# Norm squares from transposed x, two packed first transfers and more warm-up products in a hybrid attention layer

## The chip, the cores and the metric

The kernel runs on one Trainium2 chip, on 8 cores that run the same program on different data and do not talk to each other. The metric is the device time in microseconds (us) of the slowest core, as the median of several executions. The profile is one execution taken by the hardware profiler; its times count from the start of each core's span. The engines are TensorE (PE, its weight loads PEld), VectorE (DVE), ScalarE (ACT), GpSimd (POOL), and SyncE (SP), which here only issues transfers.

## What is computed

One residual layer on x of 1024 rows and 1024 columns, in float32:

```python
xn = rms_norm(x, norm_pre_g[l])
proj = jnp.einsum("bsd,dp->bsp", xn, w_in[l])
(h, b_gate, c_gate, z_conv, q, k, v, z_attn, q_idx, k_idx, w_idx) = jnp.split(proj, split_idx, axis=-1)
y_conv = short_conv_mixer(h, b_gate, c_gate, conv_w[l]) * jax.nn.silu(z_conv)
...
o = sparse_indexed_attention(q, k, v, q_idx, k_idx, w_idx, pos, top_k)
y_attn = o.reshape(B, S, D_ATTN) * jax.nn.silu(z_attn)
y = jnp.einsum("bsm,md->bsd", jnp.concatenate([y_conv, y_attn], axis=-1), w_out[l])
x = x + rms_norm(y, norm_post_g[l])
```

`rms_norm` divides each row by the root of the mean of its squares and multiplies by a gain. An indexer of 4 heads scores all keys for each query; the 256 best keys are kept and 8 heads attend to them.

## The kernel before, in words

Each core owns 128 rows of the output, but computes the keys (K), the values (V) and the indexer's keys for all 1024 rows. Precision comes from split operands: a float32 value is rounded to a high part by ScalarE (`xh`, `whi`), the rest is formed by VectorE or GpSimd (`xl`, `wlo`), and one product becomes three on TensorE (lines 546 to 548). x arrives transposed, as eight blocks `xT[k]` of 128 columns by 1024 rows; the weights arrive as 40 units of 512 KB. The row norm is not applied to x: it is divided out of the products later.

Every engine has one program written out by hand, and semaphores order them. In the opening stage:

- SP issues its transfers in a fixed order (lines 377 to 402): two halves of x block 0, the gains, the first half of the indexer key weights, 256 columns of weight unit 0, x block 1, the rest of unit 0, blocks 2 and 3, and so on to block 7; then the 8 tiles of x by rows (`rows`, line 391, 512 KB each); then the indexer query weights `iqraw` (line 393); then units 2 to 5 and small tables.
- ScalarE (lines 818 to 878) rounds each block as it lands (lines 829, 839, 844), rounds the weights, then squares the 8 row tiles with a running sum per row (line 851), takes the root (line 854), loads another function table, and rounds the indexer query weights (line 858).
- VectorE (from line 984) forms `xl` (line 990), waits for the root, takes its reciprocal `rstd` (line 1008), and forms the rest of the indexer query weights `iql` (line 1011).
- GpSimd forms `wlo` for units 0 and 1 (lines 476 and 473), both halves of unit 2 (lines 500 and 502), then waits for the indexer keys (`ki_lo`) before it goes on with units 3 to 9.
- TensorE does 11 warm-up products on the identity (line 560); then, for each block k from 0 to 7, four products for the indexer keys (lines 569 and 570) and twelve for the first half of K (line 546 to 548): 16 products of 512 columns a block. This is the **k loop**. After it come eight transposes that spread `rstd` over a bank (line 589), which ScalarE copies to `rbc` (line 862); 24 products of 260 columns for the indexer queries, which use the bank of that copy and need `iql`; parts of the second half of K; and the indexer's logits (lines 647 and 648).

VectorE then builds the scores and searches for the threshold of the 256 best keys by bisection (lines 1121 to 1168), with ScalarE counting one half; TensorE meanwhile computes V. The `bias` of that search starts the attention. Later stages hold attention, gates and the output product.

```python
for k in range(KB):
    if k % 4 == 0:
        pe.wait_ge(S["wi_lo"], k // 4 + 1)
    for n in range(2):
        pe.wait_ge(S["x_lo"], 2 * k + n + 1 if k < 2 else k + 3)
...
pe.wait_ge(S["rstd_ready"], 1)
...
pe.wait_ge(S["rbc_ready"], 1)
for k in range(KB):
    if k % 4 == 0:
        pe.wait_ge(S["iqw_lo"], k // 4 + 1)
```

Of the kernel before, what the change touches and what calls it, by code (L numbers as in the profile page):

```python
# [30 lines left out]
P = 128  # L31
# [7 lines left out]
IH = 4  # L39
# [21 lines left out]
WARM_UP = 11  # L61
# [19 lines left out]
FIRST = 2 * P  # L81

# [42 lines left out]
def build(nc, t_in, out):  # L125
# [16 lines left out]
    with ctx:  # L142
# [3 lines left out]
        xraw, _, _ = place("xraw", [P, KB, SEQ], F32, o_xl)  # L146
# [5 lines left out]
        rows = [place(f"rows{t}", [P, DM], F32, (o_KH if t < 4 else o_KL) + 4 * DM * (t % 4))[0] for t in range(TILES)]  # L152
# [26 lines left out]
        x_first, _, _ = place("x_first", [P, SEQ], F32, o_kd)  # L179
# [8 lines left out]
        def small(name, n):  # L188
# [20 lines left out]
        kiraw, _, e = place("kiraw", [P, KB, HD], F32, e)  # L209
# [50 lines left out]
            w_hi w_lo v_w_hi xg_ready row_squares first_hi first_lo std_ready rstd_ready  # L260
# [6 lines left out]
        row_loaded = [sem(f"row_loaded{t}") for t in range(TILES)]  # L267
        first_loaded = sem("first_loaded")
        x_loaded = [sem(f"x_loaded{k}") for k in range(KB)]
        x_first_loaded = [sem(f"x_first_loaded{n}") for n in range(2)]  # L270
        ki_w_loaded = [sem(f"ki_w_loaded{a}") for a in range(2)]
# [13 lines left out]
        def v_psum(t):  # L285
            return pb[V_BANK[t]].rearrange("p (a d) -> p a d", d=HD)

# [74 lines left out]
        def _(sp):  # L362
# [9 lines left out]
            def load_x(k):  # L372
                sp.dma_start(xraw[:, k, :], t_in["xT"][k]).then_inc(x_loaded[k], 16)  # L373

            with nc.allow_non_contiguous_dma(reason="small tables"):

                sp.dma_start(x_first[:, 0:HALF], t_in["xT"][0][:, 0:HALF]).then_inc(x_first_loaded[0], 16)
                sp.dma_start(gp[:], t_in["gains"]).then_inc(S["gp_loaded"], 16)
                sp.dma_start(kiraw[:, 0:4, :], t_in["w_ki"][:, 0:4, :]).then_inc(ki_w_loaded[0], 16)
                sp.dma_start(x_first[:, HALF:SEQ], t_in["xT"][0][:, HALF:SEQ]).then_inc(x_first_loaded[1], 16)  # L380
                sp.dma_start(wraw[:, 0, 0:FIRST], t_in["units"][0][:, 0:FIRST]).then_inc(first_loaded, 16)
# [4 lines left out]
                sp.dma_start(kiraw[:, 4:8, :], t_in["w_ki"][:, 4:8, :]).then_inc(ki_w_loaded[1], 16)  # L386
# [3 lines left out]
                for t in range(TILES):  # L390
                    sp.dma_start(rows[t][:], t_in["x_rows"][t * P:(t + 1) * P, :]).then_inc(row_loaded[t], 16)  # L391
# [5 lines left out]
                load_unit(3)  # L397
                sp.dma_start(cosq[:], t_in["rot_own"][0]).then_inc(S["rope_loaded"], 16)
# [62 lines left out]
        def _(pool):  # L461
# [42 lines left out]
            pool.wait_ge(S["ki_lo"], 2)  # L504
            for n in range(3, 10):
                split_unit(n)
# [35 lines left out]
        def _(pe):  # L542
# [16 lines left out]
            for _ in range(WARM_UP):  # L559
                mm(pb[7][:, 0:P], ident[:], ident[:], start=True, stop=True)  # L560
# [246 lines left out]
        def _(act):  # L807
# [11 lines left out]
            act.wait_ge(S["gp_loaded"], 16)  # L819
            def round_ki(a):  # L820
                act.wait_ge(ki_w_loaded[a], 16)
                A(wi2[:, 4 * a:4 * a + 4, 0:HD], kiraw[:, 4 * a:4 * a + 4, :], ACT.Copy).then_inc(S["wi_hi"], 1)

            for k in range(KB):
                if k == 0:
                    for n in range(2):
                        cols = slice(n * HALF, (n + 1) * HALF)
                        act.wait_ge(x_first_loaded[n], 16)
                        A(xh[:, 0, cols], x_first[:, cols], ACT.Copy, scale=gp[:, 0:1]).then_inc(S["x_hi"], 1)
                        if n == 0:  # L830
                            round_ki(0)

                    act.wait_ge(first_loaded, 16)
                    A(whi[:, 0, 0:FIRST], wraw[:, 0, 0:FIRST], ACT.Copy).then_inc(S["first_hi"], 1)
                if k == 1:
                    act.wait_ge(x_loaded[1], 16)
                    for n in range(2):
                        cols = slice(n * HALF, (n + 1) * HALF)
                        A(xh[:, 1, cols], xraw[:, 1, cols], ACT.Copy, scale=gp[:, 1:2]).then_inc(S["x_hi"], 1)
                    act.wait_ge(*unit_arrived(0))  # L840
                    A(whi[:, 0, FIRST:], wraw[:, 0, FIRST:], ACT.Copy).then_inc(S["w_hi"], 1)
                if k >= 2:
                    act.wait_ge(x_loaded[k], 16)
                    A(xh[:, k, :], xraw[:, k, :], ACT.Copy, scale=gp[:, k:k + 1]).then_inc(S["x_hi"], 1)  # L844
                if k == 3:
                    round_ki(1)
                    round_unit(1)
# [4 lines left out]
            act.wait_ge(S["consts_ready"], 1)  # L852
            act.wait_ge(S["row_squares"], TILES)
            A(stdT[:], ssT[:], ACT.Sqrt, bias=eps[:], scale=1.0 / DM).then_inc(S["std_ready"], 1)
            nc.scalar.preload_act_table(ACT.Exp)
            def round_iq(a):
# [462 lines left out]
```

## Time and profile before

| what | us |
|---|---|
| median of 3 runs (lowest to highest) | 200.81 (199.91 to 201.74) |
| the profiled execution, device time | 200.74 |
| its span on the slowest core (core 0) | 198.9 |
| spans of the eight cores | 196.4 to 198.9 |
| TensorE busy on core 0 | 182.9 (92% of the span) |
| VectorE, ScalarE, GpSimd busy | 130.4, 124.9, 121.9 |

A span runs from the first to the last instruction of a core; the device time also holds what lies around it (1.84 us in the profiled execution). "Busy" is the time in which an engine had an instruction running. The granted clock is the share of TensorE's full speed that it was allowed to run at.

### The profile page before, as it was taken

What the parts mean: (1) busy time and instruction counts of PE and PEld (TensorE: products, weight loads), DVE (VectorE), ACT (ScalarE), POOL (GpSimd) and SP (SyncE); (2) the same over time, 40 slices, a digit from 0 to 9 for tenths busy, and PEclk for the clock granted to TensorE, in tenths of its full rate; (3) what the DMA queues carried; (4) which work ended last, traced back from release to release, by engine and by line L of the source; (5) the groups of instructions that cost most, each with busy time, mean ns of one, the idle gap of its engine ahead of it and who ended that gap; (6) DMA issues with size and microseconds to landing.
All of it is one profiled execution on the core that took longest, in us unless ns stands there. A gap on an engine that the chain in (4) does not pass through costs nothing.

```text
span 198.9 us, 2796 instructions; the slowest of 8 cores (196.4 to 198.9 us)
## 1 busy us (share of the span) xinstructions
PE 182.9 (92%) x952; PEld 151.5 (76%) x952; DVE 130.4 (66%) x321; ACT 124.9 (63%) x211; POOL 121.9 (61%) x67
## 2 busy tenths in 40 slices
PE   6699999969899999999999999997999789889980
PEld 6378888857688888888888889996787577768860
DVE  0444810169947875998699999897584754794434
ACT  3476767887545736445576677662689787966550
POOL 1034000032197698793920899997999989996910
PEclk9879999999999999999999999999999999999997
DMA  4899999993827684965237179844866256383002
GB/s 105 218 333 330 340 331 332 308 311 77 233 35 210 170 227 100 306 95 129 116 54 189 79 229 318 278 141 128 289 210 216 99 213 189 143 301 109 0 0 105
DMA packets 13726, 37.77 MB, mean 190 GB/s; under 512 B 2176, under 2 KB 4608, under 8 KB 13712
## 3 DMA queue, kind: packets, MB, share of 16 engines
q1 hardware_dynamic: 13568, 37.34, 61.1%
q10 hardware_dynamic: 144, 0.26, 0.3%
q8 instruction: 7, 0.11, 0.2%
q14 instruction: 7, 0.06, 0.1%
HBM read 34.38 MB, written 0.52 MB: 175 GB/s over the span
## 4 chain that ended last, share of the span: by engine, by line
PE 58%; DVE 11%; DMA 11%; SPq 9%; issue 5%; ACT 4%; DVEq 0%; ACTq 0%
PE banks L546 14%; PE banks L548 14%; PE banks L547 14%; DMA iqraw<-w_iq 11%; PE banks L621 7%; SPq L391 4%; PE banks L756 3%; PE banks L780 2%; PE banks L767 2%; SPq L373 2%; DVE Pr L1196 2%; ACT PT L956 2%; PE banks L647 1%; DVE Kf L1018 1%; PE banks L648 1%
## 5 line engine op out<-in xcount | busy, mean ns | idle before, releaser
L473 POOL TENSOR_TENSOR wlo<-wraw,whi 128x1024 fp32r<-128x1024 f32 x25 | 59.4, 2401 | 18.5 <-ACT whi L816 9.0
L816 ACT ACTIVATE whi<-wraw 128x1024 fp32r<-128x1024 f32 x23 | 23.8, 1053 | 7.6 <-DMA wraw<-units 7.4
L546 PE MATMUL banks<-whi,xh 128*128 128x512 f32 x72 | 28.2, 392 | 0.0
L548 PE MATMUL banks<-whi,xl 128*128 128x512 f32 x72 | 28.1, 390 | 0.0
L547 PE MATMUL banks<-wlo,xh 128*128 128x512 f32 x72 | 28.0, 389 | 0.0
L546 PE MATMUL banks<-xh,whi 128*128 128x512 f32 x64 | 25.8, 403 | 0.1
L547 PE MATMUL banks<-xl,whi 128*128 128x512 f32 x64 | 25.4, 397 | 0.0
L548 PE MATMUL banks<-xh,wlo 128*128 128x512 f32 x64 | 25.4, 397 | 0.0
L913 ACT ACTIVATE junk_high<-key,cand 128x512 bf16<-128x512 int16 x16 | 11.5, 721 | 10.3 <-DVE cand L1149 10.3
L913 ACT ACTIVATE junk_low<-key,cand 128x512 bf16<-128x512 f32 x16 | 11.6, 722 | 9.0 <-DVE cand L1149 7.5
L494 POOL TENSOR_SCALAR KH<-Kf 128x1024 fp32r<-128x1024 f32 x4 | 11.1, 2774 | 9.1 <-DMA Kf<-rotG 9.1
L548 PEld LDWEIGHTS banks<-whi,xl 128*128 128x128 f32 x72 | 13.5, 188 | 2.8
L547 PEld LDWEIGHTS banks<-wlo,xh 128*128 128x128 f32 x72 | 13.5, 188 | 2.8
L546 PEld LDWEIGHTS banks<-whi,xh 128*128 128x128 f32 x72 | 13.5, 188 | 2.7
L500 POOL TENSOR_TENSOR wlo<-wraw,whi 128x512 fp32r<-128x512 f32 x1 | 1.4, 1352 | 23.1 <-ACT whi L813 23.1
L546 PEld LDWEIGHTS banks<-xh,whi 128*128 128x128 f32 x64 | 12.4, 194 | 3.6 <-DVE wlo L1000 0.8
L1196 DVE CUSTOM_DVE_ANT_0 Pr<-banks,bias 128x1024 f32<-128x1024 f32 x8 | 9.7, 1222 | 8.3 <-PE banks L756 7.0
L1206 DVE TENSOR_TENSOR PT<-banks,PT 128x1024 fp32r<-128x1024 f32 x8 | 9.8, 1224 | 7.0 <-ACT PT L956 7.0
L548 PEld LDWEIGHTS banks<-xh,wlo 128*128 128x128 f32 x64 | 12.3, 192 | 2.7
L547 PEld LDWEIGHTS banks<-xl,whi 128*128 128x128 f32 x64 | 12.3, 192 | 2.5
L990 DVE SCALAR_TENSOR_TENSOR xl<-xraw,gp,xh 128x1024 fp32r<-128x1024 f32 (+1 forms) x8 | 9.3, 1169 | 6.7 <-ACT xh L844 5.1
L473 POOL TENSOR_TENSOR more_lo<-more_raw,more_hi 128x1024 fp32r<-128x1024 f32 x5 | 12.8, 2578 | 0.0
(205 smaller groups left out, 444.7 us busy)
## 6 DMA issues: line engine op xcount, KB each, us to landing
wraw<-units SPq DMA_DIRECT2D x30, 512.0 KB, 4.5
rows<-x_rows SPq DMA_DIRECT2D x8, 512.0 KB, 18.8
xraw<-xT SPq DMA_DIRECT2D x7, 512.0 KB, 11.8
more_raw<-units SPq DMA_DIRECT2D x5, 512.0 KB, 4.2
whi_raw<-units SPq DMA_DIRECT2D x4, 512.0 KB, 6.0
iqraw<-w_iq SPq DMA_DIRECT2D x2, 520.0 KB, 20.5
adm<-admit SPq DMA_DIRECT2D x2, 512.0 KB, 5.6
xg<-own_T SPq DMA_DIRECT2D x1, 520.0 KB, 7.0
```

Source lines behind the costliest of these rows:

```text
L391: sp.dma_start(rows[t][:], t_in["x_rows"][t * P:(t + 1) * P, :]).then_inc(row_loaded[t], 16)
L473: g.tensor_tensor(unit_lo(n), unit_raw(n), unit_hi(n).bitcast(F32), ALU.subtract).then_inc(S["w_lo"], 1)
L494: g.tensor_scalar(KH[:, b, :], Kf[:, b, :], 1.0, None, ALU.mult).then_inc(S["k_hi"], 1)
L546: mm(acc, lh, rh, start=first, stop=False)
L547: mm(acc, lh, rl_, start=False, stop=False)
L548: return mm(acc, ll, rh, start=False, stop=last)
L621: i = mm(pb[CONV_BANK[b] + cb][:, 0:OWN], unit_raw(n)[:, cols], xg[:, k, :], start=(k == 0), stop=(k == KB - 1))
L816: A(unit_hi(n), unit_raw(n), ACT.Copy).then_inc(S["v_w_hi"] if n in V_UNITS else S["w_hi"], 1)
L913: A(junk_of(step)[:, HALF:SEQ], src, ACT.Sign, scale=-1.0, bias=cand[:], accum_out=below[:]).then_inc(S["below_ready"], 1)
L990: return V.scalar_tensor_tensor(xl[:, k, cols], raw, gp[:, k:k + 1], xh[:, k, cols].bitcast(F32), ALU.mult, ALU.subtract)
L1196: V.tensor_tensor_reduce(Pr[:, a % 3, :], banks[:, b0:b0 + 2, :].rearrange("p b s -> p (b s)"), bias[:], -SCALE, BIG, ALU.add, ALU.min, nm ...
L1206: V.tensor_tensor(PT[:, a % 2, :, 1, :], banks[:, 2:4, :].rearrange("p b (j s) -> p (b j) s", s=P), PT[:, a % 2, :, 0, :].bitcast(F32), AL ...
```

## The change

x by rows is no longer loaded. ScalarE squares the transposed blocks in place, two blocks behind the rounding; VectorE adds the squares of blocks 0 and 2 to 7 to those of block 1 (`squares`); TensorE, after the four indexer products of block 6, waits for the last of these sums and multiplies each of the eight 128-row tiles with a column of ones, which gives the sums of squares by row. ScalarE takes the root from that, after the roundings of the indexer query weights and of units 2, 3 and 4, which now stand ahead of it. GpSimd splits units 3 and 4 before it waits for `ki_lo`. The first five transfers become two (`first_a`: gains, first half of block 0, first half of the indexer key weights; `first_b`: second half of block 0, 256 columns of unit 0). The gains for a later use are loaded again, after unit 3. Block buffers lie where the row tiles were. The residual rows `xr` come from an input of their own. Warm-up products go from 11 to 14, and 3 more stand between the two indexer pairs of block 0.

```diff
-WARM_UP = 11
+WARM_UP = 14
+FILL = 3
+GAIN_A, X_A, KI_A = slice(0, KB), slice(KB, KB + HALF), slice(KB + HALF, KB + HALF + 4 * HD)
+X_B, W_B = slice(0, HALF), slice(HALF, HALF + FIRST)
...
-        xraw, _, _ = place("xraw", [P, KB, SEQ], F32, o_xl)
-        rows = [place(f"rows{t}", [P, DM], F32, (o_KH if t < 4 else o_KL) + 4 * DM * (t % 4))[0] for t in range(TILES)]
+        xraw = [place(f"xraw{k}", [P, SEQ], F32, (o_KH if k < 4 else o_KL) + 4 * SEQ * (k % 4))[0] for k in range(KB)]
+        squares = xraw[1]
...
-                sp.dma_start(x_first[:, 0:HALF], t_in["xT"][0][:, 0:HALF]).then_inc(x_first_loaded[0], 16)
-                sp.dma_start(gp[:], t_in["gains"]).then_inc(S["gp_loaded"], 16)
-                sp.dma_start(kiraw[:, 0:4, :], t_in["w_ki"][:, 0:4, :]).then_inc(ki_w_loaded[0], 16)
-                sp.dma_start(x_first[:, HALF:SEQ], t_in["xT"][0][:, HALF:SEQ]).then_inc(x_first_loaded[1], 16)
-                sp.dma_start(wraw[:, 0, 0:FIRST], t_in["units"][0][:, 0:FIRST]).then_inc(first_loaded, 16)
+                sp.dma_start(first_a[:], t_in["first_a"]).then_inc(first_loaded[0], 16)
+                sp.dma_start(first_b[:], t_in["first_b"]).then_inc(first_loaded[1], 16)
...
-                for t in range(TILES):
-                    sp.dma_start(rows[t][:], t_in["x_rows"][t * P:(t + 1) * P, :]).then_inc(row_loaded[t], 16)
...
                 load_unit(3)
+                sp.dma_start(gp[:], t_in["gains"]).then_inc(S["gp_loaded"], 16)
...
-            pool.wait_ge(S["ki_lo"], 2)
             for n in range(3, 10):
+                if n == RING:
+                    pool.wait_ge(S["ki_lo"], 2)
                 split_unit(n)
...
+                    if k == n == 0:
+                        warm(FILL)
+                if k == KB - 2:
+                    pe.wait_ge(S["x_summed"], KB)
+                    for t in range(TILES):
+                        i = mm(pb[2][:, t:t + 1], squares[:, t * P:(t + 1) * P], ones[:, 0:1], start=True, stop=True)
+                    i.then_inc(S["norm_psum"], 1)
...
+            def square_x(k):
+                act.wait_ge(S["x_lo"], 2 if k == 0 else 4 if k == 1 else k + 3)
+                for part in (first_a[:, X_A], first_b[:, X_B]) if k == 0 else (xraw[k][:],):
+                    A(part, part, ACT.Square).then_inc(S["x_squares"], 1)
...
-            for t in range(TILES):
-                act.wait_ge(row_loaded[t], 16)
-                A(rows[t][:], rows[t][:], ACT.Square, accum_out=ssT[:, t:t + 1]).then_inc(S["row_squares"], 1)
+                    square_x(k - 2)
+            square_x(KB - 2)
+            square_x(KB - 1)
+            for a in range(2):
+                act.wait_ge(iq_w_loaded[a], 16)
+                A(iqh[:, 4 * a:4 * a + 4, :], iqraw[:, 4 * a:4 * a + 4, :], ACT.Copy).then_inc(S["iqw_hi"], 1)
+            for n in (2, 3, 4):
+                round_unit(n)
+            act.wait_ge(S["norm_psum"], 1)
+            A(stdT[:], pb[2][:, 0:TILES], ACT.Sqrt, bias=eps[:], scale=1.0 / DM).then_inc(S["std_ready"], 1)
             nc.scalar.preload_act_table(ACT.Exp)
...
+            def add_squares(k):
+                if k == 1:
+                    dve.wait_ge(S["x_squares"], 3)
+                    for n, part in enumerate((first_a[:, X_A], first_b[:, X_B])):
+                        cols = slice(n * HALF, (n + 1) * HALF)
+                        V.tensor_tensor(squares[:, cols], squares[:, cols], part, ALU.add).then_inc(S["x_summed"], 1)
+                else:
+                    dve.wait_ge(S["x_squares"], k + 2)
+                    dve.wait_ge(S["x_summed"], k)
+                    V.tensor_tensor(squares[:], squares[:], xraw[k][:], ALU.add).then_inc(S["x_summed"], 1)
...
+                if k >= 4:
+                    add_squares(k - 3)
+            for k in range(KB - 3, KB):
+                add_squares(k)
             for a in range(2):
                 dve.wait_ge(S["iqw_hi"], a + 1)
...
-                        sp.dma_start(xr[:], t_in["x_rows"][SEQ - P:SEQ, :]).then_inc(S["xr_loaded"], 16)
+                        sp.dma_start(xr[:], t_in["x_own"]).then_inc(S["xr_loaded"], 16)
```

## Rows read from the trace of the kernel before

**Rows 1.** The cores: span and mean granted TensorE clock of each.

```profile
core 0: 198.9 us, clock 0.985
```

**Rows 2.** Chain that ended last, core 0: start us, us, what.

```profile
19.45 21.53 DMA iqraw<-w_iq
41.01 1.07 ACT iqh L858
...
43.27 1.28 DVE Kf L1018 x2
```

**Rows 3.** Timeline of PE, core 0: start, us, instruction [idle before <-releaser].

```profile
1.52 4.55 PE L560 MATMUL banks<-ident 128*128 128x128 f32 x22 [1.52 <-POOL ident L468]
7.03 0.50 PE L569 MATMUL banks<-xh,wi 128*128 128x512 f32 x1 [0.96 <-DVE wi L987]
...
14.51 0.40 PE L546 MATMUL banks<-xh,whi 128*128 128x512 f32 x1
...
31.78 0.39 PE L569 MATMUL banks<-xh,wi 128*128 128x512 f32 x1
...
39.04 1.04 PE L589 MATMUL banks<-ident,rstd 128*128 128x128 f32 x8
40.65 0.36 PE L546 MATMUL banks<-iqh,xh 128*128 128x260 f32 x1 [0.57 <-DVE iql L1011]
...
43.41 0.39 PE L546 MATMUL banks<-iqh,xh 128*128 128x260 f32 x1 [1.08 <-DVE iql L1011]
...
44.97 0.39 PE L546 MATMUL banks<-xh,whi 128*128 128x512 f32 x1
...
54.74 0.47 PE L647 MATMUL banks<-kiH,qiH 128*128 128x512 f32 x1 [0.74 <-DVE qiL L1063]
```

**Rows 4.** Start of the attention on core 0 and core 1, PE timeline.

```profile
137.24 0.50 PE L756 MATMUL banks<-KH,QTh 64*128 64x512 f32 x2 [1.03 <-issue]
...
135.57 0.50 PE L756 MATMUL banks<-KH,QTh 64*128 64x512 f32 x2
```

**Rows 5.** Windows, core 0: length, busy PE PEld DVE ACT POOL, PEclk, DMA share, GB/s.

```profile
4.00:6.00 2.00, 2.00 (x13) 1.88 (x11) 0.47 (x1) 0.72 (x1) 0.00 (x0) 1.00 0.80 197
...
7.00:8.00 1.00, 0.73 (x2) 0.30 (x2) 0.39 (x1) 0.57 (x1) 0.00 (x0) 1.00 0.49 101
...
10.00:11.00 1.00, 1.00 (x4) 0.74 (x3) 0.00 (x0) 0.76 (x2) 0.00 (x0) 0.50 1.06 427
```

**Rows 6.** Opening timeline of ACT, POOL and DVE, core 0; the last row is core 5.

```profile
10.24 1.33 ACT L839 ACTIVATE xh<-xraw,gp 128x512 fp32r<-128x512 f32 x2 [1.28 <-DMA xraw<-xT]
...
12.42 1.85 POOL L476 TENSOR_TENSOR wlo<-wraw,whi 128x768 fp32r<-128x768 f32 x1 [10.95 <-ACT whi L841]
...
18.55 1.15 ACT L844 ACTIVATE xh<-xraw,gp 128x1024 fp32r<-128x1024 f32 x1 [0.96 <-DMA xraw<-xT]
...
24.48 1.28 DVE L990 SCALAR_TENSOR_TENSOR xl<-xraw,gp,xh 128x1024 fp32r<-128x1024 f32 x1 [0.69 <-ACT xh L844]
...
18.90 1.15 ACT L844 ACTIVATE xh<-xraw,gp 128x1024 fp32r<-128x1024 f32 x1 [1.33 <-DMA xraw<-xT]
```

**Rows 7.** Groups by form on DVE, core 0, 0 to 70 us.

```profile
L1055 DVE TENSOR_TENSOR kk<-kc,ks 16x1024 f32<-16x1024 f32 x1 | 1.2, 1212 | 0.0
```

**Rows 8.** DVE timeline, one addition of 1024 columns, core 0 and core 1.

```profile
97.37 1.25 DVE L1131 TENSOR_TENSOR key<-kd,key 128x1024 f32<-128x1024 f32 x1 [1.22 <-ACT kd L921]
...
96.77 3.24 DVE L1131 TENSOR_TENSOR key<-kd,key 128x1024 f32<-128x1024 f32 x1 [1.22 <-ACT kd L921]
```

**Rows 9.** POOL timeline, core 0: the first half of unit 2.

```profile
43.16 1.35 POOL L500 TENSOR_TENSOR wlo<-wraw,whi 128x512 fp32r<-128x512 f32 x1 [23.08 <-ACT whi L813]
```

**Rows 10.** Chain that ended last, core 0: 64 fp32 products, two records each.

```profile
121.91 14.30 PE banks L621 x128
```

**Rows 11.** Core 5: PE timeline after the k loop, then a window of it.

```profile
42.01 0.36 PE L546 MATMUL banks<-iqh,xh 128*128 128x260 f32 x1 [2.01 <-DVE iql L1011]
...
43.00:44.00 1.00, 1.00 (x7) 1.00 (x7) 1.00 (x3) 0.97 (x3) 0.89 (x1) 0.50 0.88 356
```

More of the change, by code:

```diff
@@ L178, in build @@
         junk_high, _, _ = place("junk_high", [P, SEQ], BF16, o_kd)
-        x_first, _, _ = place("x_first", [P, SEQ], F32, o_kd)
+        first_a, _, e = place("first_a", [P, KB + HALF + 4 * HD], F32, o_key)
+        first_b, _, e = place("first_b", [P, HALF + FIRST], F32, e)
+        assert e <= o_kd + 4 * SEQ
+        gain = first_a[:, GAIN_A]
         kt, _, _ = place("kt", [P, SEQ], I32, o_kd)
@@ L266, in build @@
         S = {n: sem(n) for n in names}
-        row_loaded = [sem(f"row_loaded{t}") for t in range(TILES)]
-        first_loaded = sem("first_loaded")
         x_loaded = [sem(f"x_loaded{k}") for k in range(KB)]
-        x_first_loaded = [sem(f"x_first_loaded{n}") for n in range(2)]
-        ki_w_loaded = [sem(f"ki_w_loaded{a}") for a in range(2)]
+        first_loaded = [sem(f"first_loaded{n}") for n in range(2)]
+        ki_w_loaded = sem("ki_w_loaded")
         iq_w_loaded = [sem(f"iq_w_loaded{a}") for a in range(2)]
@@ L558, in _, with warm @@
             pe.wait_ge(S["ident_ready"], 2)
-            for _ in range(WARM_UP):
-                mm(pb[7][:, 0:P], ident[:], ident[:], start=True, stop=True)
+            def warm(n):
+                for _ in range(n):
+                    mm(pb[7][:, 0:P], ident[:], ident[:], start=True, stop=True)
+            warm(WARM_UP)
             for k in range(KB):
@@ L818, in _ @@
             nc.scalar.preload_act_table(ACT.Sqrt)
-            act.wait_ge(S["gp_loaded"], 16)
             def round_ki(a):
-                act.wait_ge(ki_w_loaded[a], 16)
-                A(wi2[:, 4 * a:4 * a + 4, 0:HD], kiraw[:, 4 * a:4 * a + 4, :], ACT.Copy).then_inc(S["wi_hi"], 1)
+                if a == 1:
+                    act.wait_ge(ki_w_loaded, 16)
+                A(wi2[:, 4 * a:4 * a + 4, 0:HD], ki_part(a), ACT.Copy).then_inc(S["wi_hi"], 1)
+            def square_x(k):
+                act.wait_ge(S["x_lo"], 2 if k == 0 else 4 if k == 1 else k + 3)
+                for part in (first_a[:, X_A], first_b[:, X_B]) if k == 0 else (xraw[k][:],):
+                    A(part, part, ACT.Square).then_inc(S["x_squares"], 1)
             for k in range(KB):
                 if k == 0:
[L826 to L834, printed above, removed]
+                    act.wait_ge(first_loaded[0], 16)
+                    A(xh[:, 0, 0:HALF], first_a[:, X_A], ACT.Copy, scale=gain[:, 0:1]).then_inc(S["x_hi"], 1)
+                    round_ki(0)
+                    act.wait_ge(first_loaded[1], 16)
+                    A(xh[:, 0, HALF:], first_b[:, X_B], ACT.Copy, scale=gain[:, 0:1]).then_inc(S["x_hi"], 1)
+                    A(whi[:, 0, 0:FIRST], first_b[:, W_B], ACT.Copy).then_inc(S["first_hi"], 1)
                 if k == 1:
@@ L871, in _ @@
                 A(ks[0:HD, n * HALF:(n + 1) * HALF], pb[n][HD:P, :], ACT.Copy).then_inc(S["ki_tmp"], 1)
-            for n in (3, 4, 5):
-                round_unit(n)
+            round_unit(5)
             act.wait_ge(S["iq_psum"], 1)
@@ L1011, in _ @@
                 V.tensor_tensor(iql[:, 4 * a:4 * a + 4, :], iqraw[:, 4 * a:4 * a + 4, :], iqh[:, 4 * a:4 * a + 4, :].bitcast(F32), ALU.subtract).then_inc(S["iqw_lo"], 1)
+            dve.wait_ge(S["std_ready"], 1)
+            V.reciprocal(rstd[:], stdT[:]).then_inc(S["rstd_ready"], 1)
             def scale_k(j):
@@ L1287 @@
     units += [wo.reshape(KB, P, DM)[k] for k in range(KB)]
+    w_ki = wp[:, :, 8 * DC + IH * HD:8 * DC + (IH + 1) * HD]
+    gains = np.ascontiguousarray(np.asarray(norm_pre_g)[0].reshape(KB, P).T)
+    first_unit = units[0].reshape(P, 2 * HALF)
     shared = {
[L1289 removed]
+        "gains": gains,
         "post_gains": np.ascontiguousarray(np.asarray(norm_post_g)),
         "taps": np.ascontiguousarray(np.asarray(conv_w)[0].reshape(TAPS, CB, P).transpose(2, 1, 0)),
[L1292 removed]
+        "w_ki": np.ascontiguousarray(w_ki[:, 4:8]),
         "w_iq": np.ascontiguousarray(np.concatenate([wp[:, :, 8 * DC:8 * DC + IH * HD], wp[:, :, 8 * DC + (IH + 1) * HD:]], axis=2)),
```

52 lines of the change are left out of this document (23 added, 29 removed).

## The prediction

> **What bounds the kernel now.** I read the list of cores first: core 0 is the slowest, at 198.9 us, inside an execution of 200.74 us [rows 1]; the median of the runs is 200.81, so sums against this execution hold for the median within 0.1. One per cent, about 2.0 us, is what a measurement of this kernel can tell from no change. On the page TensorE is busy 92% of the span, so a gain must come out of a gap of TensorE or out of a chain that TensorE waits for. The chain of waits goes, for its first fifth, through the transfer of the indexer query weights, which lands at 40.98 us and is rounded from 41.01 on [rows 2]. The PE timeline shows what that does: the k loop ends at 39.04 with no gap since 9.47; the 24 products of the indexer queries then start late by 0.57 and stop for 1.08 in their middle, both times for `iql`; and the logits at 54.74 wait 0.74 for the indexer chain [rows 3]. From the logits on two tracks run side by side, the search on VectorE and ScalarE and the V products on TensorE. They meet at the attention: on core 0 TensorE waits 1.03 us there and starts at 137.24, on core 1 it starts at 135.57 with no wait [rows 4]. Both tracks are released by the logits, so I carry an earlier logit start to the end one for one. The quantity to predict is therefore the start of the logits, T + R: T is the end of the k loop (39.04), R the way from there (54.74 - 39.04 = 15.70).
>
> **R, after the k loop.** The 8 row tiles (4 MB) leave the queue, so the query weights land before the root needs ScalarE, and `iql` is done inside the k loop. What then starts the query products is the copy `rbc`: the first four transposes take 0.52, ScalarE starts the copy 0.63 after T (as before) and takes 0.6, so the products start at T + 1.3. They need 44.97 - 40.65 less the gap of about 1.2 (the idle row and the start-up), 3.1 us, so they end at T + 4.35. From there TensorE ran 8.8 us without a gap to the logits (44.97 to 54.74, less the 0.74 wait and 0.15 of restart) [rows 3], which gives T + 13.15. The other strand, VectorE's, ran from the first scaling of K (43.27), right after `rbc`, 11.5 us to the logits [rows 2, 3]; from T + 1.3 it ends at T + 12.8, before TensorE. So R falls from 15.70 to 13.15, a gain of 2.55; of the 0.74 wait nothing is left. ScalarE's roundings of units 2, 3 and 4 (3 us) now stand ahead of the root, but ScalarE would only wait there for TensorE; root, table load and reciprocal (1.8 us) are covered by the 28 products that follow the norm products (6.35 us). If that cover failed, each microsecond would be one of T.
>
> **T, the k loop.** Two things can end it later or earlier. TensorE itself: the first products of block 1 start at 14.51, right after GpSimd has split unit 0 (12.42 + 1.85) [rows 3, 6]; block 6's indexer products start at 31.78 and end four products later. A product is 0.227 ((39.04 - 31.78) / 32), so they end at 32.69. Call this P. Before that only the packing moves it, below.
>
> The new wait: after block 6's indexer products TensorE waits for the last sum of squares, D. Behind it stand the norm products and 28 more products, then all of R; everything waits for it. D is VectorE's: after ScalarE has rounded block 4, VectorE has four blocks of `xl` at 1.28 [rows 6] and eight additions; the nearest row for one of 1024 columns, both inputs in SBUF, is 1.21 [rows 7]. With the first in two halves (0.68 each) that is 5.12 + 1.36 + 7.26 = 13.7; neighbours start about 0.05 before the one ahead has ended, so I take 13.5. ScalarE is not later: between roundings it squares one block at 1 us, two blocks behind, and VectorE takes 2.5 a block against ScalarE's 2.1. Block 4's rounding begins at 18.55, when it lands, and ends at 19.70 [rows 6]. Without packing D would be 33.2 and P 32.69.
>
> Packing: up to block 1 the list moves 1.28 MB in six transfers, with rows of 2 KB and less; the last lands at 10.24 [rows 6]. Between 4 and 8 us the queue moves 197 down to 101 GB/s, at 10 us, with rows of 3 and 4 KB, 427 [rows 5]. Had the stretch from 2 to 8 us run at 340 GB/s, the rate of the later page, it would have moved some 1.15 MB more: 3.4 us earlier at most; none at least, and less than none has no reason, since the bytes are the same and fewer rows are asked for. I take 2.0, somewhat above the middle, because what is packed has rows of 3 KB, as part of the fast stretch has. Then P = 30.7 (GpSimd's split moves with block 1 and unit 0) and D = 31.2.
>
> One more cost on D. ScalarE reaches unit 2 about 12 us after block 4's rounding, so GpSimd's split of its first half (1.35 [rows 9], not beside anything before) asks for SBUF within 0.1 us of VectorE's last addition. The same addition took 1.25 on core 0 and 3.24 on core 1, where GpSimd's product ran first [rows 8]. Bounds 0 and 1.35 (nothing excludes that one more, 1.3, gets in ahead); I take 0.7, as the two requests tie. D = 31.9, 1.2 after P.
>
> The Trainium skill (SBUF — State Buffer, "Who interferes with whom") says that a VectorE instruction with two SBUF inputs and a GpSimd one that reads SBUF lock each other out for a whole instruction. The pair of rows agrees, 3.24 against 1.25; by the rule the addition loses all of 1.35 or none, D 32.55 or 31.2.
>
> The norm products: 8 fp32 products of one column, a record pair each. None is in the trace. The nearest fp32 row is 14.30 us for 64 products of 130 columns, 0.223 each [rows 10]; at most they cost what warm-up products cost, 4.55 / 11 = 0.41 [rows 3], at least what transposes cost, 1.04 / 8 = 0.13. I take 0.22, because the weight load is the same and the columns are few: 1.8 us, bounds 1.0 and 3.3.
>
> T = 31.9 + 0.1 + 1.8 + 6.35 = 40.15: later than before. Logits at 53.3, 1.44 earlier than 54.74.
>
> The warm-up products: three more add 0.6 to 1.2 to a run that ended at 6.07 while the first real product came at 7.03 [rows 3]; three fill a gap. Between 9 and 12 us core 0's clock was at the lower level, 1.2 GHz [rows 5]; held at 2.4, block 0 would end 1.15 sooner, but block 1 waits for GpSimd, and D is later still: nothing, unless D is hidden. The gains' second transfer (4 KB) is needed some 50 us later: nothing. GpSimd's units 3 and 4 go into its idle time: nothing more.
>
> From core 0 to the slowest: block 4 lands on core 5 0.35 later [rows 6]; the slowest core now will be the one where squares are latest. I take that off: 1.1 us. 200.74 - 1.1 = **199.6**.
>
> **The rivals.** *No wait at block 6* (squares in time): T = 30.7 + 1.8 + 6.35 = 38.85, logits 52.0, less 0.35: 2.4 earlier, **198.3**. For it: a packing gain above mine also starts VectorE earlier, and the tie can fall well. Against: VectorE's 13.5 us are a plain sum.
>
> *The clock falls at block 6* (the slow side). On core 5, after 1.04 us of transposes and 2.01 us of idling, the granted clock goes to 0.50 [rows 11], and stays there some 3.4 us, 42.6 to 46: half of that, 1.7, is lost. Gaps up to 1.2 us after the loop cost other cores no clock. With the full 1.35, TensorE would idle 1.85 and then run products of one column. Logits 53.3 + 0.65 + 1.7 = 55.65, with 0.35 some 1.3 later: **202.0**. It decides from D = 31.3 if the clock falls (without a fall the gain is used up at D = 33.0), and is likely once the wait nears 2 us.
>
> The Trainium skill (TensorE: Matmul & The Clock Gate, Part 1) says that a TensorE left idle goes back to half rate. Core 5's row agrees, 0.50 after 2.01 us; by the rule a wait this long costs 1.7, the rival above.
>
> *The packing brings little* (0.8 us): D 33.1, logits 54.5; with 0.35 nothing is left: **200.8**. For it: the first transfer's wait is latency as well as rate. The same time comes out if the front gains and the slowest core loses the meeting at the attention, where cores 0 and 1 lie 1.7 us apart [rows 4].
>
> **How the numbers follow.** Forecast 199.6 (198.4 to 200.8): 0.40. No wait 0.25, clock 0.20, little packing 0.15. Faster than 198.8: 0.20 of the no-wait case and 0.13 of the forecast, 0.33. Slower than 202.8: a third of the clock case, 0.07. Within: 0.60. The range holds the middle of the rivals on either side: 197.3 (packing 3, cheap norm products) to 202.0.
>
> **What would show it.** In the profile after: no transfer in the chain of waits near 40 us; block 1 rounded near 8.2; TensorE idle about 1.2 us at block 6, before products of `squares`, 1.8 us in all; T near 40, the query products 1.3 after it, the logits 13.15 after it, with no idle row there. I am wrong if the wait at block 6 is under 0.3 or over 2 us, if the clock is at its lower level near 32 us, or if the logits move and the attention does not.

## The result, and the profile after

The changed kernel takes 203.93 us in the median, against 200.81: a ratio of 1.0155 (95% interval 1.0127 to 1.0184). The forecast was 199.6, the range ended at 202.0: wrong in sign and outside the range. The profiled execution took 204.58 us.

The list of cores after, which answers to [rows 1]:

```profile
core 0: 199.2 us, clock 0.984
core 1: 200.8 us, clock 0.974
core 2: 202.5 us, clock 0.981
core 3: 198.8 us, clock 0.985
core 4: 201.3 us, clock 0.974
core 5: 199.2 us, clock 0.985
core 6: 202.1 us, clock 0.981
core 7: 199.3 us, clock 0.985
```

In this execution the cores fall into two groups: 0, 3, 5 and 7 end near 199, as the slowest core did before; 1, 2, 4 and 6 end 1.5 to 3.5 us later. The chain of waits on core 2, which answers to [rows 2], tells where that begins:

```profile
15.71 1.06 ACT whi L835
...
17.71 1.05 ACT xh L866
18.79 1.55 DVE xl L1008
...
31.30 2.12 DVE xraw L1020
33.46 2.66 PE banks L590 x16
36.12 0.64 PE banks L554
36.76 0.43 PE banks L555
...
41.45 0.24 PE banks L580
```

No transfer stands near 40 us any more, as forecast: the row tiles' 4 MB no longer hold back the query weights. In their place the chain runs through ScalarE, VectorE's additions of squares and the norm products. The last column to read is the duration of one product: 0.43 from 36.76 on, 0.24 from 41.45 on. The windows of cores 0 and 1 show the clock beside it (columns: TensorE, its weight loads, VectorE, ScalarE and GpSimd busy with their instructions in brackets, granted clock, DMA share, GB/s):

```profile
core 0: us, PE busy (x) PEld busy (x) DVE busy (x) ACT busy (x) POOL busy (x), PEclk, DMA share, GB/s
34.00:36.00 2.00, 2.00 (x16) 1.87 (x16) 2.00 (x2) 0.61 (x2) 2.00 (x2) 0.98 0.00 0
36.00:38.00 2.00, 2.00 (x7) 1.52 (x6) 2.00 (x1) 0.94 (x1) 2.00 (x2) 0.50 0.00 0
38.00:40.00 2.00, 2.00 (x7) 1.59 (x6) 0.94 (x2) 0.00 (x0) 2.00 (x1) 0.66 0.00 0
...
core 1: us, PE busy (x) PEld busy (x) DVE busy (x) ACT busy (x) POOL busy (x), PEclk, DMA share, GB/s
32.00:34.00 2.00, 0.60 (x3) 0.60 (x4) 2.00 (x2) 1.29 (x2) 2.00 (x2) 0.84 0.00 0
34.00:36.00 2.00, 2.00 (x11) 2.00 (x11) 2.00 (x2) 0.00 (x0) 2.00 (x2) 0.50 0.00 0
...
40.00:42.00 2.00, 2.00 (x10) 1.65 (x9) 0.00 (x0) 0.00 (x0) 1.12 (x1) 0.95 0.00 0
```

A granted clock of 0.50 is the lower level, 1.2 GHz; a share between 0.50 and 1.00 tells how much of a window lay at it. On core 0 that is from 35.9 to 39.4, behind the norm products; on core 1 from 33.4 to 40.2, so already during them, and twice as long. All eight cores show one or the other. Below, a core "fell" when its granted clock went to 0.50 at this place. The PE timelines of core 0 and of core 2 give the same stations as [rows 3] did (last column: idle time ahead, and what ended it):

```profile
core 0 of [0, 1, 2, 3, 4, 5, 6, 7], span 199.2 us
33.32 1.95 PE L590 MATMUL banks<-ones,xraw 128*128 128x1 f32 x16 [2.19 <-DVE xraw L1020]
...
44.50 0.39 PE L554 MATMUL banks<-iqh,xh 128*128 128x260 f32 x1 [0.25 <-ACT rbc L885]
...
core 2 of [0, 1, 2, 3, 4, 5, 6, 7], span 202.5 us
33.46 2.66 PE L590 MATMUL banks<-ones,xraw 128*128 128x1 f32 x16 [2.49 <-DVE xraw L1020]
...
58.85 0.47 PE L666 MATMUL banks<-kiH,qiH 128*128 128x512 f32 x1 [0.78 <-DVE qiL L1097]
```

The same readings for all cores, from their timelines (us; "norm products" runs from the start of the first to the start of the next K product, "28 products" from there to the transposes, T):

| core | wait | norm products | 28 products | T | logits | span |
|---|---|---|---|---|---|---|
| 0 | 2.19 | 1.81 | 8.09 | 43.22 | 56.15 | 199.2 |
| 1 | 2.16 | 3.43 | 8.05 | 44.88 | 57.82 | 200.8 |
| 2 | 2.49 | 2.52 | 8.99 | 44.97 | 58.85 | 202.5 |
| 3 | 1.96 | 1.81 | 8.08 | 42.95 | 55.89 | 198.8 |
| 4 | 2.08 | 2.73 | 8.77 | 44.49 | 57.73 | 201.3 |
| 5 | 1.97 | 1.81 | 8.07 | 43.16 | 56.10 | 199.2 |
| 6 | 2.09 | 2.68 | 8.82 | 44.82 | 58.96 | 202.1 |
| 7 | 1.81 | 1.81 | 8.07 | 43.11 | 56.05 | 199.3 |

At full clock 28 products take 6.4 to 6.5. So the low clock costs 1.6 us on four cores (1.7 was worked out from [rows 11]) and 3.2, the norm products' part included, on the others, and the slowest of eight cores sets the time.

Why the wait is 2 us and not 1.2 is told by ScalarE and VectorE on core 0, which answer to [rows 6]:

```profile
8.32 1.34 ACT L861 ACTIVATE xh<-xraw,first_a 128x512 fp32r<-128x512 f32 x2 [0.25 <-DMA xraw<-xT]
...
15.57 1.06 ACT L835 ACTIVATE whi<-wraw 128x1024 fp32r<-128x1024 f32 x1 [1.03 <-DMA wraw<-units]
16.54 1.04 ACT L847 ACTIVATE xraw<-xraw 128x1024 f32<-128x1024 f32 x1
17.48 1.14 ACT L866 ACTIVATE xh<-xraw,first_a 128x1024 fp32r<-128x1024 f32 x1
```

```profile
18.66 1.54 DVE L1008 SCALAR_TENSOR_TENSOR xl<-xraw,first_a,xh 128x1024 fp32r<-128x1024 f32 x1 [2.77 <-ACT xh L866]
...
27.19 6.08 DVE L1020 TENSOR_TENSOR xraw<-xraw,xraw 128x1024 f32<-128x1024 f32 x4
33.19 5.64 DVE L1043 TENSOR_TENSOR iql<-iqraw,iqh 128x1040 fp32r<-128x1040 f32 x2
```

Beside the last of these additions (it ends at 33.27) GpSimd splits unit 2:

```profile
30.88 1.30 POOL L507 TENSOR_TENSOR wlo<-wraw,whi 128x512 fp32r<-128x512 f32 x1 [11.77 <-ACT whi L832]
```

Block 1 is rounded 1.92 earlier than before, block 4 only 1.07 (17.48 against 18.55). ScalarE idles 1.03 us for unit 1, rounds it, squares block 1, and only then comes to block 4; there is no idle time ahead of that rounding, so the block had landed by then (early_square, below, shows that this order is not the whole cause). VectorE meanwhile idles 2.77.

### The profile page after: what moved, and what is told of

It is laid out like the page before. It is cut to its first block, busy times and chain, and to the rows that moved or that the text cites. A ratio compares the mean times of both kernels' runs of the same rounds, so it can differ in the third digit from the quotient of the medians.

```text
span 202.5 us, 2847 instructions; the slowest of 8 cores (198.8 to 202.5 us)
## 1 busy us (share of the span) xinstructions
PE 187.8 (93%) x980; PEld 157.1 (78%) x980; DVE 142.0 (70%) x329; ACT 122.3 (60%) x204; POOL 121.6 (60%) x67
## 4 chain that ended last, share of the span: by engine, by line
PE 63%; DVE 15%; DMA 8%; issue 6%; ACT 5%; SPq 2%; DVEq 0%; ACTq 0%
PE banks L554 15%; PE banks L555 15%; PE banks L556 15%; PE banks L640 7%; DMA wraw<-units 6%; DVE xraw L1020 4%; PE banks L775 3%; PE banks L799 2%; PE banks L786 2%; DMA ks<-kk 2%; DVE Pr L1230 2%; ACT PT L975 2%; PE banks L590 1%; PE banks L666 1%; PE banks L667 1%
## 5 line engine op out<-in xcount | busy, mean ns | idle before, releaser
L480 POOL TENSOR_TENSOR wlo<-wraw,whi 128x1024 fp32r<-128x1024 f32 x25 | 61.3, 2478 | 38.2 <-DVE kiH L1095 16.9
L556 PE MATMUL banks<-xh,wlo 128*128 128x512 f32 x64 | 25.9, 405 | 0.0
L555 PE MATMUL banks<-xl,whi 128*128 128x512 f32 x64 | 25.9, 405 | 0.0
L1008 DVE SCALAR_TENSOR_TENSOR xl<-xraw,first_a,xh 128x1024 fp32r<-128x1024 f32 (+1 forms) x8 | 9.4, 1180 | 5.9 <-ACT xh L866 5.3
L970 ACT ACTIVATE Pr<-Pr,nmax 128x1024 f32<-128x1024 f32 x8 | 9.2, 1148 | 5.8 <-DVE nmax L1230 5.8
L1177 DVE TENSOR_SCALAR_CACHE_REDUCE junk_high<-key,cand 128x512 bf16<-128x512 int16 x16 | 11.9, 745 | 0.5
```

The source lines that it names most:

```text
L480: g.tensor_tensor(unit_lo(n), unit_raw(n), unit_hi(n).bitcast(F32), ALU.subtract).then_inc(S["w_lo"], 1)
L555: mm(acc, lh, rl_, start=False, stop=False)
L556: return mm(acc, ll, rh, start=False, stop=last)
L1008: return V.scalar_tensor_tensor(xl[:, k, cols], raw, gain[:, k:k + 1], xh[:, k, cols].bitcast(F32), ALU.mult, ALU.subtract)
L1177: V.tensor_scalar(junk_of(step)[:, 0:HALF], src, cand[:], None, ALU.is_gt, ALU.add, accum_out=cnt[:]).then_inc(st, 1)
```

## The experiments

All twelve start from the changed kernel unless they say otherwise. The letters of the theories are those of the quoted expectations; T is the start of the transposes. Ratios are to the kernel before on the same chip (three chips were used), whose median there was 201.94 (first four), 200.92 (next four) and 202.26 (last four).

**fill_wait.** Is it the idling?

```diff
                 if k == KB - 2:
+                    warm(10)
                     pe.wait_ge(S["x_summed"], KB)
```

> Ten products on the identity stand ahead of the wait at block 6; nothing else is changed, the output is the same. Theory C (the idle wait of 1.8 to 2.5 us is what sends the clock to its lower level, and the low clock is most of the loss): the granted clock stays at 1.00 from 30 to 46 us on all cores, the last sum is still at 33.3, the norm products take 1.8 on every core, the 28 products behind them 6.35, the eight transposes start near 41.5 on all cores (now 43.2 on four, 44.5 to 45.0 on the others), and the slowest core gains about 3: 200.5 to 201.2. Theory K (the products of one column are what lets the clock fall, with or without a wait): the clock still falls behind them, the transposes start at 43 or later, the time is 202.5 or more.

Measured: 202.61, ratio 1.0044 (1.0017 to 1.0071). Five cores had no idle time left ahead of the norm products; none of them fell, and their transposes start at 41.7 to 42.5. Three had 0.22 to 0.34 left; two of these fell (T 43.6 and 43.7), one did not. So the fall is most of the loss, and it comes of what TensorE does there; but an idle time of a quarter of a microsecond ahead of the products of one column can still bring it: neither C nor K as stated.

**norm_later.** The wait and the norm products behind block 6's K products.

```diff
-                if k == KB - 2:
-                    pe.wait_ge(S["x_summed"], KB)
-                    ...
                 for cb in range(2):
                     ...
+                if k == KB - 2:
+                    pe.wait_ge(S["x_summed"], KB)
+                    ...
```

> The wait and the eight norm products stand behind the twelve K products of block 6 instead of ahead of them; the output is the same. Theory C: the sums are done (33.3) when TensorE arrives there (31.0 + 2.7 = 33.7), so no wait and no fall of the clock; transposes at 33.7 + 1.8 + 3.6 = 39.1, the query products 1.3 later, the logits about 12.7 after the transposes, near 51.8, about 2.9 earlier than in the kernel before; carried one for one, 197.9 (197.3 to 199). Theory K: the clock falls during or behind the norm products all the same, 16 products at half the clock, 1.7 to 3.4 lost: 199.6 to 201. Theory E (the logits' start is not what sets the end): logits at 51.8, the end near 200.5.

Measured: 198.44, ratio 0.9871 (0.9734 to 1.0008, four runs); the interval just takes in no change, and norm_later_b below, the same kernel, settles it. No wait, no fall on any core, transposes at 39.4 to 40.1, logits at 52.4 to 53.0, spans of 195.7 to 196.6. Core 0:

```profile
34.61 1.84 PE L601 MATMUL banks<-ones,xraw 128*128 128x1 f32 x16
36.31 0.49 PE L580 MATMUL banks<-xh,wi 128*128 128x512 f32 x1
...
40.08 1.03 PE L608 MATMUL banks<-ident,rstd 128*128 128x128 f32 x8
```

The place of the norm products, and with it the end of the wait, turned the change from a loss into a gain. E is refuted: the logits' start does set the end.

**early_square.** The wait made short at its old place, by earlier sums.

```diff
                         round_ki(1)
+                        square_x(1)
                         round_unit(1)
-                    square_x(k - 2)
+                    else:
+                        square_x(k - 2)
...
                 if k == 3:
                     rest_of_ki(1)
+                    add_squares(1)
                 if k >= 4:
-                    add_squares(k - 3)
+                    add_squares(k - 2)
```

> Block 1 is squared ahead of the rounding of unit 1, where ScalarE idled 1.03 us, and VectorE adds the first pair of squares in its own idle time ahead of block 4; one addition less stands behind block 4. The norm products stay ahead of the K products of block 6; the output is the same. Theory C and the plain sum of VectorE's work: block 4 is rounded at 16.7 (now 17.5), the last sum is at 33.3 - 0.8 - 1.3 = 31.2, or up to 0.5 later with the lock, so TensorE waits at most 0.7, the clock stays at 1.00, the transposes start near 39.4, the time is 198.2 (197.6 to 199.3). Theory K: the clock falls behind the norm products all the same, transposes at 41 or later, 199.9 to 201.5. If block 4 has not landed by 16.7, the sum is 0.8 later, the wait 1.0, and the time 199.

Measured: 201.30, ratio 0.998 (0.9938 to 1.0021). The sums are done at 31.4 to 32.4, around the forecast's 31.9, and TensorE waits 0.18 to 0.86. Five cores fell all the same (transposes at 41.4 to 41.8), three did not (39.8, 40.1, 40.7), among them the one that waited longest:

```profile
core 2: us, PE busy (x) PEld busy (x) DVE busy (x) ACT busy (x) POOL busy (x), PEclk, DMA share, GB/s
36.00:38.00 2.00, 2.00 (x11) 1.64 (x10) 0.97 (x2) 0.05 (x1) 2.00 (x1) 1.00 0.00 0
...
core 7: us, PE busy (x) PEld busy (x) DVE busy (x) ACT busy (x) POOL busy (x), PEclk, DMA share, GB/s
36.00:38.00 2.00, 2.00 (x6) 1.52 (x6) 0.47 (x2) 0.00 (x0) 2.00 (x1) 0.50 0.00 0
```

Core 2 waited 0.86, core 7 0.27: the clock was not a matter of the wait's length alone. The time is in the range of theory K. Block 4 was not rounded at 16.7, though no square stands between unit 1 and it any more: on six of eight cores ScalarE waits for it to land, on core 0 until 17.47, where the kernel after had 17.48:

```profile
17.47 1.15 ACT L866 ACTIVATE xh<-xraw,first_a 128x1024 fp32r<-128x1024 f32 x1 [0.49 <-DMA xraw<-xT]
```

So the last case of the expectation came (block 4 not landed by 16.7), and the sums are earlier mainly because one addition less stands behind block 4 and the last three take 3.87 together: GpSimd starts on unit 2 only at 31.61, when the last of them ends.

**pool_after_sum.** GpSimd kept off until the sums are done.

```diff
             n = K_UNITS[2]
+            pool.wait_ge(S["x_summed"], KB)
             pool.wait_ge(S["k2_hi"], 1)
```

> GpSimd starts to split unit 2 only when all sums are done; the output is the same. The lock theory: the last addition takes 1.24 (now 2.12), the sum is done at 32.4, TensorE waits 1.4 instead of 2.2. Whether the clock falls after 1.4 is open: if not, transposes at 40.6 and a time near 199.8; if it does, transposes at 42.3 to 43.5 and 201.5 to 202.8. If the long last addition is not GpSimd's doing, it stays at 2.1 and the time at 203.9.

Measured: 203.26, ratio 1.0074 (1.0037 to 1.0111). VectorE on core 0:

```profile
27.47 5.21 DVE L1021 TENSOR_TENSOR xraw<-xraw,xraw 128x1024 f32<-128x1024 f32 x4
32.59 3.47 DVE L1044 TENSOR_TENSOR iql<-iqraw,iqh 128x1040 fp32r<-128x1040 f32 x2
```

The last four additions take 5.21 instead of 6.08, the whole 0.87 off the last one, and so on all eight cores (5.20 to 5.21 against 6.08 to 6.09): GpSimd's work beside that addition cost it 0.87. The wait shrank to 0.8 to 1.8, and six of eight cores fell; the two that did not fall ended at 196.9 and 196.6.

**norm_later_twice.** norm_later with every norm product issued twice: the products of one column, longer, with no wait (the edit is shown against norm_later).

```diff
-                    for t in range(TILES):
+                    for t in (*range(TILES), *range(TILES)):
                         i = mm(pb[2][:, t:t + 1], squares[:, t * P:(t + 1) * P], ones[:, 0:1], ...)
```

> As norm_later, but each of the eight norm products is issued twice (same values): 3.6 us of products of one column, with no wait ahead of them. Theory S (the wait and the products of one column add up to one thin stretch of TensorE, and the longer it is, the more often the clock falls: so far 1.8 us on 13 cores no fall, 2.0 to 2.7 a fall on 7 of 11, 2.6 to 3.6 on 6 of 8, 3.6 to 4.3 on 8 of 8): a fall on 6 to 8 cores, transposes near 42.6 there. Theory I (only idling counts): no fall on any core, transposes 1.8 later than in norm_later, at 41.2 to 41.9.

Measured: 202.21 (one run). Six of eight cores fell, five of them without any idle time ahead, one with 0.16. Cores 0 and 2 (32 records are 16 products):

```profile
core 0 of [0, 1, 2, 3, 4, 5, 6, 7], span 196.7 us
33.59 3.63 PE L601 MATMUL banks<-ones,xraw 128*128 128x1 f32 x32
...
40.84 1.03 PE L608 MATMUL banks<-ident,rstd 128*128 128x128 f32 x8
...
core 2 of [0, 1, 2, 3, 4, 5, 6, 7], span 200.4 us
34.05 4.55 PE L601 MATMUL banks<-ones,xraw 128*128 128x1 f32 x32
...
44.49 1.04 PE L608 MATMUL banks<-ident,rstd 128*128 128x128 f32 x8
```

On cores 2, 5 and 7 the clock fell during these products, 2.0 to 2.5 us after the first of them (core 2's 16 products take 4.55 instead of 3.63); on cores 1, 4 and 6 right behind them. Theory I is refuted: TensorE counted as busy in every row of that stretch, and its clock fell.

**wait_alone.** The wait without products of one column behind it.

```diff
                 if k == KB - 2:
                     pe.wait_ge(S["x_summed"], KB)
-                    for t in range(TILES):
-                        ...
...
+                if k == KB - 2:
+                    for t in range(TILES):
+                        ...
             pe.wait_ge(S["consts_ready"], 1)
```

> The wait for the last sum stays at block 6 (about 2 us), but the norm products stand behind the twelve K products, so the wait is followed by products of 512 columns. Theory S: a thin stretch of 1.8 to 2.5, a fall on about half of the cores (3 to 6), transposes at 41.6 without and 43.3 with it. Theory O (idling alone is harmless, the products of one column behind it are needed): no fall, transposes at 41.6 on all cores, the time near 200.5. Theory I: a fall on nearly all cores.

Measured: 202.50 (one run). After waits of 1.66 to 2.53 three cores fell (T 43.0 to 43.7) and five did not (41.1 to 42.5). The wait was not always longer on the cores that fell; core 0, which fell, and core 4, which did not:

```profile
33.54 0.80 PE L554 MATMUL banks<-xh,whi 128*128 128x512 f32 x1 [2.40 <-DVE xraw L1020]
34.19 0.50 PE L554 MATMUL banks<-xh,whi 128*128 128x512 f32 x1 [2.53 <-DVE xraw L1020]
```

Theories O and I are refuted. S fits; it gives only a chance for each core, and one execution cannot tell its size.

**front_alone.** The kernel before with the packed transfers and the warm-up products only (rows loaded and squared as before).

> The kernel before with the two packed transfers and the new warm-up products, nothing else: rows are loaded and squared as before. Theory Q (the query weights behind the 4 MB of rows set the start of the logits): the k loop ends up to 1.7 earlier, the query weights land at most 1.0 earlier than 40.98 on core 0, the second half of the query products still waits for them, the logits start 0 to 1.0 earlier, the time is 0 to 0.5% below before. Theory R (the front alone is worth its lead): logits 1.7 earlier, 0.9% below before.

Measured: 200.91, ratio 0.999 (0.9955 to 1.0026). The k loop ends at 37.2 to 37.6, 1.5 us earlier in the mean of the cores, and TensorE then waits up to 2.36 for the query weights' rest, whose rounding ScalarE does behind the eight row tiles and the root; core 1:

```profile
37.31 1.06 PE L602 MATMUL banks<-ident,rstd 128*128 128x128 f32 x8 [0.26 <-DVE rstd L1017]
40.73 0.36 PE L554 MATMUL banks<-iqh,xh 128*128 128x260 f32 x1 [2.36 <-DVE iql L1020]
```

In time Q holds, and R's 0.9% lies outside the interval: while the rows are loaded, most of the front's lead is lost behind them. By core Q was too strict. The logits start 0.7 earlier in the median of the cores, but 1.73 earlier on core 0 (53.01), where the second half of the query weights is rounded from 38.8 on, 2.2 earlier, and not 1.0 at most.

**rows_alone.** The change without packing and warm-up (11 and no fill).

> The kernel after without the packed transfers and with 11 warm-up products and no fill: only the new way of the norm, the order of ScalarE and GpSimd. VectorE starts on block 4 about 1.0 later than in the kernel after (rounding at 18.55, not 17.5), so the last sum is at 34.3; TensorE comes to block 6 1.7 later, at 32.7, and waits 1.6. With a fall of the clock on most cores, as theory S has it for a stretch of 3.4, the transposes are at 44.2, about the time of the kernel after (203 to 205, ratio 1.010 to 1.022); with none, 42.5 and 201.5. If packing was worth all of its 1.7 us, the time is 205.5.

Measured: 205.18, ratio 1.0212 (1.0175 to 1.025). So the new way of the norm, at this place, is what costs. The front takes back some 0.6% of it, which the intervals of this ratio and of the changed kernel's (1.0127 to 1.0184) do not quite separate.

**norm_later_b, later_early, later_no_warm, norm_spread.** Which version is best, and two edits that the forecast costed at nothing. later_early is norm_later with early_square's edit; later_no_warm is norm_later with `WARM_UP = 11` and `FILL = 0`; norm_spread is early_square with the norm products taken from their place and this:

```diff
+                        if k == KB - 2 and (cb, n) == (1, 0):
+                            pe.wait_ge(S["x_summed"], KB)
-                        i = k_job(cb, n, k, k // 4, k % 4)
+                        i = k_job(cb, n, k, k // 4, k % 4, norm if k == KB - 2 and cb else None)
```

where `norm` issues the next norm product behind each product of the job; the last two, not shown, stand behind the first product of each indexer pair of block 7.

> The kernel norm_later once more, with more runs. The theory as it stands (no thin stretch over 1.8 us, so no fall; logits near 52.5; about 143.3 us from there to the end): 198.3 (197.7 to 199.0), ratio to before 0.981 to 0.99.

> norm_later with the early squares too: the sums are done at about 31.8, 2 us before TensorE asks for them. The theory: nothing waits for the sums in norm_later any more, so nothing is gained: within 0.3% of norm_later. Rival: the query weights' rest on VectorE, which follows the sums, then ends at 37.5 and not 39.4, and the root's reciprocal behind it too; where that was what held the transposes, up to 0.3 us is gained.

> norm_later with 11 warm-up products and none between the two indexer pairs of block 0. If the warm-up products are worth nothing, as forecast (block 1 waits for GpSimd anyway): within 0.3% of norm_later. If the clock falls in the opening without them, as it did between 9 and 12 us in the kernel before, and block 0 ends after GpSimd has split unit 0, up to 1.2 us is lost: 0 to 0.6% above norm_later.

> Early squares, and the eight norm products no longer in a row: one behind each of the last six K products of block 6, one behind the first product of each indexer pair of block 7. If the weight load of a product of one column is hidden by the product of 512 columns ahead of it, the eight cost 0.3 to 1.0 us in place of 1.75, the k loop ends at 38.0 to 38.6, and the time is 0.4 to 0.7% below norm_later. If it isn't, the cost stays at 1.75 and the time that of norm_later. No fall of the clock in either case.

| kernel | median | ratio to before (95%) |
|---|---|---|
| norm_later_b | 199.49 | 0.9863 (0.9814 to 0.9913) |
| later_early | 198.44 | 0.9841 (0.9794 to 0.9887) |
| later_no_warm | 200.65 | 0.9914 (0.9881 to 0.9947) |
| norm_spread | 198.52 | 0.9836 (0.9799 to 0.9873) |

The first, second and fourth can't be told apart; each beats both kernels. In norm_spread a product of 512 columns and the norm product behind it take 0.45 on core 1 (34.13, 34.58, 35.03), 0.22 more than the one alone: nothing of the norm product is hidden there, and the case that the expectation put second came. later_no_warm stands 0.5 to 0.8% above them; its interval is clear only of norm_spread's, so that the warm-up products are worth something here is likely and not settled.

The traces show what they do. With 11 warm-up products and no fill the clock fell between 8 and 11 us on four of eight cores of the kernel before, on four of rows_alone and on two of later_no_warm; with 14 and the fill, on none of the 88 cores of the other eleven profiles. On the two cores of later_no_warm the K products of block 1 start at 14.2 and 14.5, on its others at 12.5 to 13.3, and T is 40.5 and 40.9 against 39.4 to 39.9.

## Why the prediction was wrong

**R, the way from T to the logits: right on six cores.** Forecast 13.15, measured 12.93 on core 0, 12.94 on four more and 13.24 on core 4; the query products start 1.28 after T. On cores 2 and 6, the two slowest, VectorE ends last and R is 13.9 and 14.1: it waits 0.99 and 1.25 for the transfer that swaps halves of the indexer's keys, which was not in the forecast.

**The carry to the end: right in kind.** From logits to the end of the span all runs show 142.9 to 144.7, as before (144.2 on core 0, 142.9 on core 1).

**P: near.** Forecast 30.7, measured 31.13 on core 0 (33.32 - 2.19).

**The norm products: right at full clock,** 1.81 where 1.8 was taken.

**D, the last sum: 1.4 too early, and the first step that failed.** The prediction let block 4's rounding move by the whole 2.0 of the packing. It moved by 1.07, 0.93 short. The lead was 1.92 at block 1, but unit 1 was rounded only 0.96 earlier (15.57 against 16.53): from 8 to 12 us the queue of core 0 moved 328 to 427 GB/s in the kernel before and 240 to 352 in the kernel after. Unit 1's rounding and a square stood ahead of block 4 too ("ScalarE is not later", the prediction said), but early_square moved the square and block 4 was still rounded at 17.47, after waiting for its transfer. So the term that was too large is the lead of the packing at block 4; the order of ScalarE alone does not explain it. The lock of [rows 8] cost 0.88 on the last addition, and 0.26 more was lost on block 4's `xl` beside GpSimd's split of unit 1, together 1.14 where 0.7 was taken. 31.9 + 0.93 + 0.44 = 33.27, as measured on core 0. The Trainium skill (SBUF — State Buffer, "Who interferes with whom") has a VectorE instruction with two SBUF inputs and a GpSimd one that reads SBUF lock each other out for a whole instruction; pool_after_sum agrees, 0.87 gone with GpSimd held back.

**The clock: the step that decided.** The fall was a rival (202.0, chance 0.20), tied to a wait that "nears 2 us". The sum took the norm products and the 28 products behind them at full clock, 1.8 and 6.35; on the slowest four cores they took 3.2 more, on the other four 1.6. Two things were missing. First, the norm products themselves count with the wait: early_square put D where the forecast had it, with waits of 0.2 to 0.9, and five of eight cores fell. Second, the slowest of eight cores counts, so one that falls is enough. What TensorE did ahead of the K products, and on how many cores the clock fell:

| wait | norm products | where | fell |
|---|---|---|---|
| none | 1.8 | norm_later, norm_later_b, later_early; five cores of fill_wait | 0 of 29 |
| 0.2 to 0.9 | 1.8 | early_square; three cores of fill_wait | 7 of 11 |
| 0.8 to 1.8 | 1.8 | pool_after_sum | 6 of 8 |
| 1.4 to 2.7 | 1.8 | seven cores of rows_alone | 6 of 7 |
| 1.8 to 2.5 | 1.8 | the kernel after | 8 of 8 |
| 1.7 to 2.5 | none behind it | wait_alone | 3 of 8 |
| none | 3.5 | norm_later_twice | 6 of 8 |

(One core of norm_later_b waited 0.16.) The table counts profiled executions only. In five executions of norm_later, norm_later_b, later_early and norm_spread that were not profiled, one core ended 1.3 to 2.1 us behind the next, at a mean clock of 0.985 to 0.989; whether it fell at this place is not known. So even with D as forecast, one fall of 1.7 on the slowest core makes 201.3 of 199.6; early_square's median is 201.30 (its profiled execution took 200.62).

On cores 0, 3, 5 and 7 the rival came nearly as written: one fall of 3.4 us, logits at 55.9 to 56.2 where it had 55.65, or 56.0 with the 0.35. In the kernel after the clock fell earlier on four cores, during the norm products, and stayed low for 6.8 us instead of 3.4; these cores set the time. T on core 2: 40.15 forecast, 1.5 more for D, 3.3 more for norm products and K products at the low clock, 44.97 measured. From there R adds 0.73, the 0.35 taken for the slowest core goes off, and the way to the end is 0.5 shorter than core 0's before (143.7 against 144.2): 4.7 of the 5.0 by which the profiled execution missed 199.6; the rest is time outside the span (2.08, not 1.84). The Trainium skill (TensorE: Matmul & The Clock Gate, Part 1) has an idle TensorE go back to half rate; wait_alone agrees on three cores of eight, but in norm_later_twice it fell on cores that did not idle at all, and here the measurement decides.

**Packing and warm-up:** the front as a whole is worth nothing that the runs can tell on the kernel before (front_alone), where the row tiles hide it, and some 0.6% of the ratio where they are gone (rows_alone against the kernel after), hardly clear of the noise. That the warm-up products are worth nothing, because block 1 waits for GpSimd anyway, was not confirmed: in the kernel after TensorE waits for GpSimd there on one core of eight, and without the extra products the clock fell in the opening on some cores, at a cost of about 1 us of T in later_no_warm. **GpSimd's units 3 and 4:** the forecast had nothing; VectorE's `iql` beside them takes 5.64 for two, against 1.24 each in front_alone, where GpSimd splits nothing then. In no version without the rows did the query products wait for it.

What stays open: why the clock stayed low twice as long on four cores of the kernel after, and what the packing is worth without the warm-up products, which was not run.

## What to carry to other kernels

When a wait and small products are put into TensorE's stream, ask for the length of the whole thin stretch, not for the idle time alone, and put the stretch where the data has long been ready: the same eight products cost 1.8 us in one place and, with the low clock that they helped to bring, 5 in another. On several cores a fall costs as soon as one core has it, so a rival with a fair chance on each core is the likely case for the metric (if the cores fall independently, which was not tested). And a lead at the front of a queue is to be followed transfer by transfer and through every engine's own order: it was 1.92 us at block 1, 1.07 at block 4 and VectorE, and 1.6 at TensorE.

## What the hardware showed that was not expected

- Where products of one column went on back to back for 3.5 us, the clock fell on six of eight cores, on three of them during these products (norm_later_twice; five of the six had no idle time ahead). Where they went on for 1.8 us with no wait ahead, none of 29 cores fell.
- The same idle time (2.3 and 2.5 on cores 1 and 4 of wait_alone, 2.4 and 2.5 on cores 0 and 2) was followed by a fall on some cores and by none on others.
- A product of one column costs 0.22 also between products of 512 columns.
